# One hybrid encoder step: the fetched rows of the last prompt tile in one batch of 128 tokens

### What does this kernel compute?

```
s1, s2 = q[:, :, 0] @ pk1, q[:, :, 1] @ pk2           # 8 heads, 128 keys each
v1, i1 = top_k(s1, 16); v2, i2 = top_k(s2, 16)
cand = v1[..., :, None] + v2[..., None, :]
sc, pos = top_k(cand, 16)                              # 16 of 256 pairs
e = take_along_axis(i1 * 128 + i2, pos)                # expert numbers
gate = softmax(sc)
act = gelu(einsum('tpkd,td->tpk', u_tab[e], h))
out = einsum('tpk,tpkd->td', gate * act, v_tab[e])
```

### Which lines change?

The last prompt tile becomes one batch of 128 tokens, a token per partition and one choice per step: steps 0 to 127. The sample tokens keep their layout: steps 128 to 159. So the accumulator has two parts instead of five, and its 12 KB per partition go to three more row buffers (VROWS 14). The prompt tile's numbers, addresses and gates are written where they are used, and 12 small DMAs for the samples are left. The fold of the prompt tile becomes a product with the identity of 128 columns, 8 matmuls. Cells are fetched 16 at first (eight steps ahead and the first eight), then one ahead of each row, and DVE takes them in chunks of eight, with four semaphores in turn. Rows are used from tile 9 on, one each 0.7375 tiles. POOL waits for all 160 rows before it sums squares at the end.

```diff
-BATCH_OF = tuple((0, row) for row in range(0, P, NG)) + ((1, 0),)
-NB = len(BATCH_OF)
+NB = 2
...
-VROWS, ROWS_EARLY = 11, 8
-NROWS = NB * STEPS
-ROW_FROM = 11
+VROWS, ROWS_EARLY = 14, 8
+CELLS_AT, CELL_SEMS = 8, 4
+NROWS = P + STEPS
+ROW_FROM = 9
...
-        sact_landed = [sem(f"sact_landed{b}") for b in range(NB)]
+        sact_landed = [sem(f"sact_landed{b}") for b in range(CELL_SEMS)]
...
-            def gather_activation(b, j):
+            def gather_activation(n):
 
                 pool.indirect_dma_start(
-                    out=sact[:, b, j:j + 1], out_offset=None,
+                    out=sact[:, n:n + 1], out_offset=None,
                     in_=d["act"].rearrange("g j p (t one) -> (g j p t) one", one=1),
-                    in_offset=bass.IndirectOffsetOnAxis(ap=aidx[:, b, j:j + 1], axis=0),
-                ).then_inc(sact_landed[b], 16)
+                    in_offset=bass.IndirectOffsetOnAxis(ap=aidx[:, n:n + 1], axis=0),
+                ).then_inc(sact_landed[n // CELLS_AT % CELL_SEMS], 16)
 
             pool.wait_ge(samp_ready, 1)
             for k in range(KG):
                 to, src = slice(NG * k, NG * k + NG), slice(STEPS * k, STEPS * k + STEPS)
-                for b, (of, row) in enumerate(BATCH_OF):
-                    rows = slice(row, row + NG)
-                    pool.dma_start(eidx[to, b], eu[rows, of, src]).then_inc(shuf_landed, 16)
-                    pool.dma_start(gk[to, b], gk_of[rows, of, src]).then_inc(shuf_landed, 16)
-                    pool.dma_start(aidx[to, b], au[rows, of, src]).then_inc(shuf_landed, 16)
-            pool.wait_ge(shuf_landed, 16 * KG * 3 * NB)
+                pool.dma_start(eidx[to, P:NROWS], eu[0:NG, src]).then_inc(shuf_landed, 16)
+                pool.dma_start(gk[to, P:NROWS], gk_of[0:NG, src]).then_inc(shuf_landed, 16)
+                pool.dma_start(aidx[to, P:NROWS], au[0:NG, src]).then_inc(shuf_landed, 16)
+            pool.wait_ge(shuf_landed, 16 * KG * 3)
...
-            for j in range(STEPS):
-                gather_activation(0, j)
-            cells = [(b, j) for b in range(1, NB) for j in range(STEPS)]
+            for n in range(2 * CELLS_AT):
+                gather_activation(n)
             pool.wait_ge(unit_done, 4 + 2 * (NPQ + KEYS))
             for n in range(ROWS_EARLY, NROWS):
-                for _ in range(1 + (n % 8 == 0)):
-                    if cells:
-                        gather_activation(*cells.pop(0))
+                if n + CELLS_AT < NROWS:
+                    gather_activation(n + CELLS_AT)
                 gather_row(n)
-            assert not cells
-
-            pool.wait_ge(row_used, NROWS - NG)
+
+            pool.wait_ge(row_used, NROWS)
...
-            pe.wait_ge(row_used, (NB - 1) * STEPS)
+            pe.wait_ge(row_used, P)
             for c in range(C):
-                for b in range(NB - 1):
-                    pe.matmul(bank[c][:, ND + b * NG:ND + (b + 1) * NG], acc[:, b, c * P:(c + 1) * P], fold[:],
-                              start=False, stop=False)
+                pe.matmul(bank[c][:, ND:TP], acc[:, 0, c * P:(c + 1) * P], ident[:], start=False, stop=False)
...
-                step.link(dve.tensor_copy(eu[rows, of], ef))
+                step.link(dve.tensor_copy(eu[rows] if of else eidx[:, 0:P], ef))
...
-            def gate_weights(b):
-
-                dve.wait_ge(shuf_landed, 16 * KG * 3 * NB)
-                dve.wait_ge(sact_landed[b], 16 * STEPS)
-                step.link(dve.tensor_tensor(sact[:, b], gk[:, b], sact[:, b], ALU.mult))
+            def gate_weights(n):
+
+                if n == P:
+                    dve.wait_ge(shuf_landed, 16 * KG * 3)
+                k, some = n // CELLS_AT, slice(n, n + CELLS_AT)
+                dve.wait_ge(sact_landed[k % CELL_SEMS], 16 * CELLS_AT * (k // CELL_SEMS) + 16 * CELLS_AT)
+                step.link(dve.tensor_tensor(sact[:, some], gk[:, some], sact[:, some], ALU.mult))
 
             def add_row(n):
 
-                b, j, q = n // STEPS, n % STEPS, n % VROWS
-                if j == 0:
-                    gate_weights(b)
+                b, q = n // P, n % VROWS
+                if n % CELLS_AT == 0:
+                    gate_weights(n)
```

More of the change, by code:

```diff
@@ L349, in encoder_step @@
         es = picked.place("es", [P, PH, TOPK])
[L350 to L356, removed]
+        eu = picked.place("eu", [P, P], U32)
+        au = picked.place("au", [P, P], U32)
+        eidx = picked.place("eidx", [P, NROWS], U32)
+        aidx = picked.place("aidx", [P, NROWS], U32)
+        gk_of = picked.place("gk_of", [P, P])
+        gk = picked.place("gk", [P, NROWS])
+        sact = picked.place("sact", [P, NROWS])
         assert picked.end <= ret.start_of["hit"]
@@ L853, in gather_row @@
             def gather_row(n):
-                b, j = n // STEPS, n % STEPS
                 if n >= VROWS:
@@ L860, in gather_row @@
                     in_=d["v"].rearrange("g j k c n -> (g j k) (c n)"),
-                    in_offset=bass.IndirectOffsetOnAxis(ap=eidx[:, b, j:j + 1], axis=0),
+                    in_offset=bass.IndirectOffsetOnAxis(ap=eidx[:, n:n + 1], axis=0),
                 ).then_inc(row_landed[n % VROWS], 16)
-            def gather_activation(b, j):
+            def gather_activation(n):
                 pool.indirect_dma_start(
-                    out=sact[:, b, j:j + 1], out_offset=None,
+                    out=sact[:, n:n + 1], out_offset=None,
                     in_=d["act"].rearrange("g j p (t one) -> (g j p t) one", one=1),
-                    in_offset=bass.IndirectOffsetOnAxis(ap=aidx[:, b, j:j + 1], axis=0),
-                ).then_inc(sact_landed[b], 16)
+                    in_offset=bass.IndirectOffsetOnAxis(ap=aidx[:, n:n + 1], axis=0),
+                ).then_inc(sact_landed[n // CELLS_AT % CELL_SEMS], 16)
             pool.wait_ge(samp_ready, 1)
@@ L2233, in _ @@
                 ef = es[rows].rearrange("p h k -> p (h k)")
-                step.link(dve.tensor_copy(eu[rows, of], ef))
+                step.link(dve.tensor_copy(eu[rows] if of else eidx[:, 0:P], ef))
                 step.link(dve.tensor_scalar(ef, ef, float(T), float(t * P), ALU.mult, ALU.add))
                 step.link(dve.tensor_scalar(ef, ef, number[rows], None, ALU.add))
-                step.link(dve.tensor_copy(au[rows, of], ef))
+                step.link(dve.tensor_copy(au[rows] if of else aidx[:, 0:P], ef))
             dve.tensor_reduce(fold[:], ident[:].rearrange("p (k t) -> p t k", t=NG), AX_X, ALU.add)
@@ L2242, in _ @@
             for rows, t, of in SPARSE:
-                step.link(dve.tensor_copy(gk_of[rows, of].rearrange("p (h k) -> p h k", h=PH), gate[rows, :, t]))
+                to = gk_of[rows] if of else gk[:, 0:P]
+                step.link(dve.tensor_copy(to.rearrange("p (h k) -> p h k", h=PH), gate[rows, :, t]))
             dve.sem_inc(samp_ready, 1)
@@ L2297, in add_row @@
                     dve.wait_ge(row_used, n)
-                if j == 0:
-                    dve.tensor_scalar(acc[:, b], vrow[q][:], sact[:, b, 0:1], None, ALU.mult).then_inc(row_used, 1)
+                if n % P == 0:
+                    dve.tensor_scalar(acc[:, b], vrow[q][:], sact[:, n:n + 1], None, ALU.mult).then_inc(row_used, 1)
                 else:
-                    dve.scalar_tensor_tensor(out=acc[:, b], in0=vrow[q][:], scalar=sact[:, b, j:j + 1], in1=acc[:, b],
+                    dve.scalar_tensor_tensor(out=acc[:, b], in0=vrow[q][:], scalar=sact[:, n:n + 1], in1=acc[:, b],
                                              op0=ALU.mult, op1=ALU.add).then_inc(row_used, 1)
```

### What did one profiled run look like?

How to read it: one execution, slowest core, us unless ns; L and a number is a source line. 1 busy time by engine, 2 the same in 40 slices (tenths; PEclk the granted TensorE clock), 3 DMA queues, 4 the chain that set the end, 5 groups by cost and what they waited for, 6 DMA issues and landing times.

```text
span 2087.9 us, 38240 instructions
## 1 busy us (share of the span) xinstructions
PE 1974.6 (95%) x13934; PEld 1924.9 (92%) x13934; DVE 1335.0 (64%) x2436; ACT 795.0 (38%) x1329; POOL 1078.5 (52%) x860
## 2 busy tenths in 40 slices
PE   4999997987999999999999999999999998999898
PEld 4898896987998899999999999999999998999898
DVE  6443544433379879999997822222368887878786
ACT  5344434422333543443434444334333332333332
POOL 3222122413332577477677677800388888888430
PEclk9999999998999999999999999999999999999998
DMA  5544532121165244344444344565469999999991
GB/s 195 185 143 130 179 100 79 66 73 64 52 201 159 78 132 139 129 134 138 129 135 134 130 138 133 167 247 189 157 224 374 362 364 346 349 350 370 395 376 59
DMA packets 188499, 391.45 MB, mean 187 GB/s; under 512 B 33136, under 2 KB 102416, under 8 KB 188304
## 3 DMA queue, kind: packets, MB, share of 16 engines
q1 hardware_dynamic: 146064, 306.22, 43.3%
q0 software_dynamic: 42368, 84.46, 11.2%
HBM read 322.25 MB, written 68.09 MB: 187 GB/s over the span
## 4 chain that ended last, share of the span: by engine, by line
PE 70%; POOL 16%; issue 5%; DVE 4%; DMA 3%; ACT 2%; DVEq 0%; ACTq 0%; SPq 0%; POOLq 0%
PE bank L931 21%; PE bank L933 21%; PE bank L932 20%; POOL sact L866 9%; POOL vrow L858 6%; DMA wring<-in_v 1%; PE bank L1004 1%; PE bank L1312 1%; PE bank L1213 1%; PE bank L995 1%; PE bank L1241 1%; DMA vrow<-in_v,eidx 1%; DVE rmo L2000 1%; PE bank L1049 1%; PE bank L1018 1%
## 5 line engine op out<-in xcount | busy, mean ns | idle before, releaser
L931 PE MATMUL bank<-h_hi,u_hi 128*128 128x272 f32 x3136 | 915.7, 292 | 33.6 <-DVE h_lo L1872 9.4
L933 PE MATMUL bank<-h_hi,u_lo 128*128 128x272 f32 x3136 | 911.1, 291 | 0.0
L932 PE MATMUL bank<-h_lo,u_hi 128*128 128x272 f32 x3136 | 905.6, 289 | 0.0
L931 PEld LDWEIGHTS bank<-h_hi,u_hi 128*128 128x128 f32 x3136 | 594.6, 190 | 42.4 <-issue 15.2
L932 PEld LDWEIGHTS bank<-h_lo,u_hi 128*128 128x128 f32 x3136 | 595.1, 190 | 0.6
L933 PEld LDWEIGHTS bank<-h_hi,u_lo 128*128 128x128 f32 x3136 | 593.3, 189 | 0.0
L832 POOL DMA_INDIRECT scratch_gates<-total,gidx x384 | 440.6, 1147 | 165.4 <-issue 115.1
L764 POOL TENSOR_TENSOR u_lo<-wring,u_hi 128x1024 fp32r<-128x1024 f32 x72 | 178.4, 2478 | 489.5 <-ACT u_hi L1438 401.7
L2123 DVE TENSOR_TENSOR u_lo<-wring,u_hi 128x1024 fp32r<-128x1024 f32 x252 | 307.5, 1221 | 161.8 <-ACT u_hi L1705 133.9
L931 PE MATMUL bank<-w_hi,u_hi 128*128 128x384 f32 x1016 | 345.7, 340 | 27.0 <-DVE w_lo L2282 27.0
L1705 ACT ACTIVATE u_hi<-wring 128x1024 fp32r<-128x1024 f32 x271 | 285.7, 1054 | 191.8 <-PE bank L933 109.5
(11 more groups left out here) (288 smaller groups left out, 1741.7 us busy)
## 6 DMA issues: line engine op xcount, KB each, us to landing
wring<-in_u SPq DMA_DIRECT2D x128, 512.0 KB, 3.7
wring<-in_v SPq DMA_DIRECT2D x128, 512.0 KB, 8.1
scratch_act<-actb SPq DMA_DIRECT2D x128, 272.0 KB, 2.1
scratch_gates<-zeros SPq DMA_DIRECT2D x64, 384.0 KB, 4.6
g<-scratch_gates SPq DMA_DIRECT2D x32, 768.0 KB, 11.0
a<-scratch_act SPq DMA_DIRECT2D x31, 768.0 KB, 7.7
wring<-in_w_in SPq DMA_DIRECT2D x28, 512.0 KB, 4.1
wring<-in_w_x SPq DMA_DIRECT2D x24, 512.0 KB, 5.1
```

The source lines that it names most:

```text
L931: pe.matmul(out, whi, xhi, start=first, stop=False)
L932: pe.matmul(out, whi, xlo, start=False, stop=False)
L933: return pe.matmul(out, wlo, xhi, start=False, stop=last)
```

### How long did it take before?

| what | value |
|---|---|
| median of 3 runs | 2088.95 us (2086.97 to 2092.54) |
| profiled execution, its own time | 2089.69 us |
| its span | 2087.9 us |
| PE busy | 1974.6 us (95%) |
| DVE busy | 1335.0 us (64%) |
| ACT busy | 795.0 us (38%) |
| POOL busy | 1078.5 us (52%) |
| mean granted PE clock | 0.979 |
| bytes moved by DMA | 391.45 MB, 187 GB/s over the span |

### What was expected?

POOL, full with cell and row gathers, delivers rows late and costs PE about 40 us of the second product. 2089.7 - 28 (tile loop) - 9.7 (fold) = 2052 us, range 2038 to 2074.

### Did it help?

The edit saved 2.3% of the run time.

The changed kernel takes 2041.21 us (median of 4 runs, 2040.95 to 2042.84) against 2089.93 before in the same comparison: a ratio of 0.9771, 95% interval 0.9759 to 0.9783. The forecast was 2052, range 2038 to 2074: right in sign and inside the range, 11 us too slow in the middle. The time lies at the floor that the prediction named.

The account below looks back on a forecast made before the run.

Parts of the forecast that it names:

- POOL's order is what bounds: Second product's tile loop: POOL is full with cell and row gathers, so rows reach DVE late; about 40 us lost.
- Rate and head start: POOL's gathers: row 8 issued near 1515 instead of 1540, then 3.16 us a row; lead falls from 30 to 17 us.
- Fourteen buffers, nothing: Row buffers: three more hold at most 1.5 MB or 4 us of DMA; nothing counted apart.
- Cell waits, nothing: DVE's waits for cell chunks: 20 of eight cells replace five; nothing lost, 7 us of added DVE work hidden.
- The fold, 9.7 us: PE's fold after the tile loop: 10.1 us becomes 2.3, plus 1.9 of clock; 9.7 us gained, bounds 0 and 10.
- the row taken: Fold estimate's nearest trace row: four ones matmuls of 128 columns in 1.16 us, 0.29 each, so 2.3 us.
- The DMA's own limit: 12 of the 40 us stay: Tile loop transfers: limit taken as 375 GB/s against 391 demanded; 8 us lost plus 4 of clock, gain 28.
- the 40 us: PE's loss in the second product's tile loop: 555.99 us for 124 tiles against 515.8 at full pace.
- Starved tiles: Rival in the tile loop: deeper row queue delays v tiles, 45 us lost in place of 40, 2085 us; chance 0.05.

Follow-up runs that it names:

- Experiment 2: Kernel before with cells in chunks of eight (16 first, then one ahead of each row) and rows from tile 9; old layout, fold, eleven buffers: 2052.69 us.
- experiment 6: Changed kernel with rows used from tile 11 on instead of tile 9: 2042.84 us, ratio 0.9769.
- experiment 4: Changed kernel with 16 cells first, then nine cells for each eight rows as before, eight semaphores: 2066.95 us, ratio 0.9872.
- experiment 5: Changed kernel with 32 cells in front of row 8, then one cell for each row, eight semaphores: 2070.50 us, ratio 0.9916.
- experiment 1: Changed kernel with eleven row buffers instead of fourteen: 2042.92 us, ratio 0.9768.
- Experiment 3: Changed kernel with the fold as 32 matmuls of 32 columns instead of 8 of 128: 2051.75 us, ratio 0.9812.
- experiments 7 and 8: Changed kernel with eleven buffers and an unread extra load, tiles 24 to 124, of 64 KB, then 128 KB a tile: 2059.38 and 2074.11 us.
- experiment 8: Changed kernel with eleven buffers and an unread extra load of 128 KB a tile, tiles 24 to 124: 2074.11 us, ratio 0.9923.

### Why was the prediction right, and where it was off?

- *POOL's order is what bounds.* Right. Experiment 2 gets all of the tile loop back with the order of cells and the start at tile 9, and by experiment 6 that start is not needed.
- *Rate and head start.* The terms were 3.16 us a row and row 8 at 1515; measured 3.14 and 1518.86. The lead was to fall from 30 to 17 us; rows were used 30 us after their issue at the start and 21 near the end. By the prediction's sums the head start was the smaller item (a lead of 30 us at row 8 instead of 23, against some 36 us from the rate over 144 rows); experiments 4 and 5 show that each alone brings back less than half. The account of the kernel before was off in this: row 8 was used 18 us after its issue, not 23, and the lead was down to 10 us at row 20, where the prediction had it last for 46 rows.
- *Fourteen buffers, nothing.* Right (experiment 1).
- *Cell waits, nothing.* Right: no wait on the cells is left, and a chunk's multiply takes 0.16 us.
- *The fold, 9.7 us.* Measured 8.4 + 1.7 = 10.1 in the traces of before and after. Experiment 3 gave 8.5 in its trace and 8.8 to 10.5 in the medians, because the grant fell later there: the 10.1 belongs to this pair of traces, and a fold in 32 pieces cost 8.5 to 10 us by all of them. The 128-column matmul cost 0.21 us, not 0.29. The 1.16 us of the row taken run to the end of the last record, which in four matmuls weighs twice as much as in eight (by the same count the new fold is 1.95/8 = 0.24).
- *The DMA's own limit: 12 of the 40 us stay.* This is the term that was off, and it makes up nearly all of the 11 us between forecast and time. It was mis-sized: it measured 0 (PE took 516.4 us to the fold, at full pace 515.8). I took 375 GB/s, between a stretch at 366 and one at 380, though neither stretch had been short of anything: each carried what was asked, and both are lower bounds. The only stretch in which transfers were short of the engines was the burst at 401, with few but large packets; 375 was below everything that spoke of a limit. The limit is some 390 GB/s (experiments 7 and 8), and the demand, with POOL's pace of a row each 3.14 us, is 387. The limit is real, and the changed kernel stays just short of it. That the time still lies in the range is because its lower end was worked out with all 40 us gained.
- *Starved tiles.* The rival did not come about, but its mechanism is real: it is in the earlier trace rows and in experiment 4, where it cost some 11 us. It belonged in the account of the kernel before, as a part of its 40 us that goes as soon as POOL has nothing to catch up: there the four tiles from 100 on, within the burst, took 26.8 us instead of 16.64.

### What carries over to other kernels?

A producer that issues one by one (here POOL at 1.58 us an instruction) is judged by its lead: the head start, less per item the difference between its period and the consumer's, and this must stay above the landing time to the last item. Work put ahead of need, here 32 cells before the first row and one extra per eight rows, is paid out of that lead twice, once when the lead is gone and again when the producer catches up in a burst that takes the engines from urgent transfers. And a transfer rate read in a stretch where nobody waits for transfers is a demand, not a limit; an added load shows the limit, and the count of packets by size, times the median time of each, came within 1% of it here.

### What did the runs show of the hardware that was not expected?

- The granted clock fell to 1.2 GHz with PE busy all the time: 64 records of 32-column fp32 matmuls, 27 to 29 in 3 us, then 0.55 and 0.50 (experiment 3). With 16 records of 128 columns in 1.7 us it stayed at 1.00. Whether the fewer columns or the shorter time kept it there no run separates.
- An fp32 matmul of 128 columns took 0.21 us in a dense sequence (8 in 1.70 us), hardly more than one of 32 columns at full clock: at 27 to 29 records in 3 us, two to a matmul, that is 0.21 to 0.22 us.
- DMA share stands at 1.00 to 1.04 for everything between 366 and 401 GB/s, so it doesn't tell how near the limit is. At share 1.03 there were 387 GB/s with PE full, and 389 with PE held (experiment 8, 1800 to 1980).
- Two queues with a backlog each moved the same number of packets, 2002 and 1993 in 30 us (experiment 4) and 1978 and 1979 (experiment 5, 1960 to 1990), although those of one had 3.6 KB and those of the other 2.4 to 2.5. In the earlier trace rows it was 2217 and 1854.
